# Summing eight modulation blocks over the partitions with split operands instead of native products

**Trace summary.** How to read it: one execution, slowest core, us unless ns; L and a number is a source line. 1 busy time by engine, 2 the same in 40 slices (tenths; PEclk the granted TensorE clock), 3 DMA queues, 4 the chain that set the end, 5 groups by cost and what they waited for, 6 DMA issues and landing times.

```text
span 1128.3 us, 15870 instructions
## 1 busy us (share of the span) xinstructions
PE 1074.3 (95%) x6008; PEld 924.0 (82%) x6009; DVE 711.2 (63%) x1022; ACT 478.4 (42%) x594; POOL 85.6 (8%) x108
## 2 busy tenths in 40 slices
PE   6899999999999999999999999989999999999994
PEld 1688989999999997777889978877888888878771
DVE  5899885511222114477775566587468888888828
ACT  1632121113243223332542120415568888888805
POOL 3000000000000000000011200010011121212030
PEclk9999999999999999999999999699999999999997
DMA  8755622212222262305430081443499999999772
GB/s 352 308 193 218 220 98 76 78 38 94 76 75 76 74 205 94 103 19 129 151 149 1 1 317 56 187 160 154 191 384 388 394 413 415 395 406 396 303 261 115
DMA packets 43601, 218.87 MB, mean 194 GB/s; under 512 B 3705, under 2 KB 19301, under 8 KB 31385
## 3 DMA queue, kind: packets, MB, share of 16 engines
q1 hardware_dynamic: 35721, 191.66, 44.6%
q0 software_dynamic: 4512, 14.90, 3.8%
q10 hardware_dynamic: 3316, 11.58, 2.7%
HBM read 196.56 MB, written 21.57 MB: 193 GB/s over the span
## 4 chain that ended last, share of the span: by engine, by line
PE 68%; DMA 11%; DVE 10%; ACT 4%; issue 4%; SPq 1%; POOL 0%; ACTq 0%; DVEq 0%; POOLq 0%
PE bank L1005 18%; PE bank L1007 17%; PE bank L1006 17%; DMA z<-w_gate_rows 6%; DMA z<-h_d,a_col 3%; PE bank L1148 2%; PE bank L996 2%; DMA z<-x_cols 2%; PE bank L1162 2%; DVE g_hl L1898 2%; ACT g_hl L874 1%; PE bank L1164 1%; PE bank L1305 1%; PE bank L1065 1%; PE bank L1339 1%
## 5 line engine op out<-in xcount | busy, mean ns | idle before, releaser
L1005 PE MATMUL bank<-hT_hi,w_hl 128*128 128x320 f32 x704 | 218.5, 310 | 0.0
L1006 PE MATMUL bank<-hT_lo,w_hl 128*128 128x320 f32 x704 | 217.6, 309 | 0.0
L1007 PE MATMUL bank<-hT_hi,w_hl 128*128 128x320 f32 x704 | 217.5, 309 | 0.0
L1465 DVE TENSOR_TENSOR w_hl<-r,w_hl 128x1024 fp32r<-128x1024 f32 x52 | 63.2, 1222 | 138.6 <-ACT w_hl L691 138.6
L1005 PEld LDWEIGHTS bank<-hT_hi,w_hl 128*128 128x128 f32 x704 | 132.1, 188 | 6.1 <-issue 6.0
L1006 PEld LDWEIGHTS bank<-hT_lo,w_hl 128*128 128x128 f32 x704 | 132.1, 188 | 0.0
L1007 PEld LDWEIGHTS bank<-hT_hi,w_hl 128*128 128x128 f32 x704 | 132.1, 188 | 0.0
L691 ACT ACTIVATE w_hl<-r 128x1024 fp32r<-128x1024 f32 x52 | 54.1, 1052 | 93.5 <-PE bank L1007 93.5
L1898 DVE TENSOR_TENSOR g_hl<-z,g_hl 128x2048 fp32r<-128x2048 f32 x32 | 72.0, 2287 | 21.8 <-ACT g_hl L874 21.8
L1898 DVE TENSOR_TENSOR d_hl<-z,d_hl 128x2048 fp32r<-128x2048 f32 x30 | 67.4, 2288 | 20.0 <-ACT d_hl L874 20.0
L1556 DVE SCALAR_TENSOR_TENSOR z<-z,cond 128x512 f32<-128x512 f32 x112 | 75.4, 738 | 0.0
(11 more groups left out here) (364 smaller groups left out, 2237.6 us busy)
## 6 DMA issues: line engine op xcount, KB each, us to landing
z<-w_gate_rows SPq DMA_DIRECT2D x16, 2048.0 KB, 11.4
z<-w_up_rows SPq DMA_DIRECT2D x16, 2048.0 KB, 11.4
z<-w_down_rows SPq DMA_DIRECT2D x16, 2048.0 KB, 10.7
r<-w_in_blocks SPq DMA_DIRECT2D x26, 1024.0 KB, 4.7
z<-w_ada_blocks SPq DMA_DIRECT2D x8, 2048.0 KB, 8.7
y_d<-r ACTq DMA_DIRECT2D x17, 512.0 KB, 11.3
y_d<-zeros SPq DMA_DIRECT2D x1, 4608.0 KB, 19.4
r<-w_ada_blocks SPq DMA_DIRECT2D x4, 1024.0 KB, 8.1
```

The source lines that it names most:

```text
L1005: MM(dst, sta(0), mov(0), start=start, stop=False)
L1006: MM(dst, sta(0), mov(1), start=False, stop=False)
L1007: return MM(dst, sta(1), mov(0), start=False, stop=stop)
L1465: V.tensor_tensor(w[:, f % 2, 1], raw[f // 2][:, :, (f % 2) * P:(f % 2 + 1) * P], w[:, f % 2, 0].bitcast(F32), ALU.subtract).then_inc(w_lo, 1)
```

**Timings so far.**

| | before |
|---|---|
| time, median of 3 runs | 1127.66 us (1127.31 to 1132.5) |
| the profiled execution | 1130.59 us, span 1128.3 us |
| granted TensorE clock, mean | 0.984 |
| TensorE busy | 1074.3 us (95%) |
| VectorE busy | 711.2 us (63%) |
| ScalarE busy | 478.4 us (42%) |
| GpSimd busy | 85.6 us (8%) |

**Task.**

```python
shift1, scale1, gate1, shift2, scale2, gate2 = split(mod, 6)      # each D_MODEL = 1024 wide
# mod = silu(cond) @ w_ada + b_ada, with cond = c_ctx (context) and c (latent): 2 rows x 6144
h = x * (1 + scale1) + shift1          # 128 context + 512 latent tokens: T = 640
z = h @ w_in + b_in                    # 1024 x 6672: q, k, v, o, Fourier channels, gates
A = bidirectional_mlstm(q, k, v, i, f) ; B = real(fft2(u))
x = LN(alpha * x + gate1 * ((sigmoid(g_a) * A + sigmoid(g_b) * B) @ w_out))
x = LN(alpha * x + gate2 * MoE(x * (1 + scale2) + shift2))
```

**Patch.** The native products of the late blocks are replaced. ScalarE copies the two accumulators of a block (128x1024) to a rounded part `acc_hi` (float32r), GpSimd subtracts it from the accumulators to give `acc_lo` in place, and TensorE sums both parts for both rows with four single-pass fp32r matmuls of 128x512. Their stationary operand is `pick_r`, 128x128 with ones in one column and zeros elsewhere, so the result fills a whole bank, of which rows 0 and 1 are used. ScalarE does its copy at the start of every even tile's step, ahead of that tile's move out of PSUM and of the next high part. `acc_hi` has one buffer. The semaphores `mb_full` are folded into `raw_full`.

```diff
+        acc_hi = at("acc_hi", [P, 2, 512], Z_AT + 4 * 10496)
+        acc_lo = [at(f"acc_lo{s}", [P, 2, 512], Z_AT + 4 * (19968 + 1024 * s)) for s in range(2)]
+        pick_r = at("pick_r", [P, 2, P], Z_AT + 4 * 11520)
...
-        mb_full = [sem(f"mb_full{s}") for s in range(2)]
+        mb_full, MB_SEEN = raw_full, 16 * N_ZB
...   GpSimd
+            pool.wait_ge(pool_setup, 11)
+            for m in range(LATE_ADA):
+                pool.wait_ge(late_hi, m + 3)
+                acc = zf[:, 19968 + 1024 * (m % 2):20992 + 1024 * (m % 2)].rearrange("p (c n) -> p c n", c=2)
+                nc.gpsimd.tensor_tensor(acc_lo[m % 2][:, :, :], acc, acc_hi[:, :, :].bitcast(F32), ALU.subtract).then_inc(late_lo, 1)
             pool.wait_ge(mod_ready, N_ADA + 1)
...   ScalarE
-            def z_block(b, last=False, fifth=False, gate=False):
+            def late_high(m, s):
+                act.wait_ge(ada_dve, 16 * m + 48)
+                if not (isinstance(m, int) and m == 0):
+                    act.wait_ge(late_mm, m)
+                A(acc_hi[:, :, :], zf[:, 19968 + 1024 * s:20992 + 1024 * s].rearrange("p (c n) -> p c n", c=2), ACT.Copy).then_inc(late_hi, 1)
+
+            def z_block(b, last=False, fifth=False, gate=False, late=False):
                 for f in range(4):
+                    if late and f % 2 == 0:
+                        late_high(2 * b + f // 2, f // 2)
                     act.wait_ge(z_mm, 4 * b + f + 1)
...
-            with act.Fori(0, 4) as i:
-                z_block(i)
+            for c in range(2):
+                A(pick_r[:, c, :], zeros[:, :], ACT.Copy).then_inc(act_chain, 1)
+            chain[0] += 2
+            act.wait_ge(act_chain, chain[0])
+            for c in range(2):
+                A(pick_r[:, c, c:c + 1], ones[:, 0:1], ACT.Copy).then_inc(late_hi, 1)
+            z_block(0, late=True)
+            with act.Fori(1, 4) as i:
+                z_block(i, late=True)
...   TensorE
             def reduce_late(m, s):
 
-                pe.wait_ge(ada_dve, 16 * m + 48)
+                pe.wait_ge(late_lo, m + 1)
                 for c in range(2):
-                    last = MM(bank[4 + s][0:2, :], pick[:, 2 * c:2 * c + 2], ada_acc[s][c], start=(c == 0), stop=(c == 1))
+                    MM(bank[4 + s][:, :], pick_r[:, c, :], acc_hi[:, c, :], start=(c == 0), stop=False)
+                    last = MM(bank[4 + s][:, :], pick_r[:, c, :], acc_lo[s][:, c, :], start=False, stop=(c == 1))
                 last.then_inc(late_mm, 1)
```

More of the change, by code:

```diff
@@ L274, in build @@
         late_mm = sem("late_mm")
+        late_hi = sem("late_hi")
+        late_lo = sem("late_lo")
         wgate_hi = sem("wgate_hi")
@@ L1700, in masked @@
                 d = q % 2
-                dve.wait_ge(mb_full[q % 2], 16 * (q // 2) + 16)
+                dve.wait_ge(mb_full[q % 2], MB_SEEN + 16 * (q // 2) + 16)
                 V.tensor_tensor(md.rearrange("p (b t) -> p b t", b=NL), mb[q % 2].rearrange("p (b t) -> p b t", b=NL),
```

**After the run.** Run time went up by 0.81%.

The changed kernel took 1136.59 us (median of 8 runs, 1134.64 to 1144.28) against 1127.92 us before (8 runs, 1127.31 to 1132.5): a ratio of 1.0081, 95% interval 1.0052 to 1.0110. It is 8.7 us slower. The forecast was 1128.0 us, in a range of 1124.5 to 1132.5. Five of the eight runs after took 1134.6 to 1137.3 us, the other three 1140.7 to 1144.3 us at a lower mean clock (0.975 to 0.978); no trace shows what sets these three apart.

A forecast was written before the change was run, and what follows sets the result against it. TensorE set the pace at 16.09 us a round; after the change VectorE's 15.9 us loop would. About 1 us gained over seven rounds was to cancel a first sum 2.7 us late, partly won back: 1128.0 us, range 1124.5 to 1132.5.

The forecast's parts named there:

- TensorE's share: Late-block stretch: four fp32r products take about 0.95 us, so TensorE alone needs 15.15 us for two tiles, 0.93 us less.
- VectorE's loop: Late-block rounds: 13.73 us of work plus 2.2 us from ScalarE's order make 15.9 us, only 0.2 us under 16.09.
- the sum for the likeliest case: Late-block stretch: about 1 us gained over seven rounds and the first round's loss cancel, within 1.5 us either way.
- the strongest way to the other side: Late-block rounds: GpSimd's 3.1 us passes slow VectorE by 0.8 us a round, giving 1134 us; slower by over 0.5%: 0.16.
- the first sum: First late round: after copy (1.05 us) and subtraction (3.1 us) TensorE starts 2.7 us late, part won back later.
- the last round: End of the late blocks: it has no accumulation and hides the rest behind the high part it waits for anyway.

**Why the prediction was wrong.**

**The main cause.** The change is slower because GpSimd's subtraction and VectorE's passes with two operands in SBUF can't run side by side, and the subtraction falls on the path that had become the longest. After a block of accumulations VectorE waits 2.1 us for ScalarE's copy, move and high part; then it splits the next weight tile (subtracts the rounded high part from it), and just there GpSimd is subtracting, so the split takes 2.15 us instead of 1.20. That is some 0.94 us behind each of the eight blocks, 7.5 us in all. With the subtraction cut to a sixteenth of its width and all else kept, the splits took 1.2 us again and the stretch in question, from the first accumulation pass of the late blocks to the second move of the V tiles (the tiles worked behind them), fell from 151.5 to 144.2 us, by 7.3 us. That kernel took 1127.5 us, 0.9970 of the kernel before measured beside it; the changed one took 1136.6 us, 1.0081 of it. (The kernel before took 1127.9 us beside the changed one and 1130.0 to 1130.6 us beside the experiments, so it is the ratios that compare.)

**TensorE's share was right.** The forecast put four fp32r products at 0.95 us in place of 1.88 us, and TensorE's own round (two tiles and a late sum) at 15.15 us. Where nothing else stood in the way (short subtraction, copy moved behind the high part), the round was 15.00 us against 16.09.

**VectorE's loop was right as far as it went.** The forecast said that ScalarE's program order would chain copy, move and high part into VectorE's loop and make it 15.9 us. With the short subtraction, and ScalarE's order as in the change, the round was 15.85 us in the mean. ScalarE's copy in the same place, but with the native products kept, left the kernel at 1130.65 us (0.9991 to 1.0025 of before), since 15.9 us is still under TensorE's old 16.09.

**The step that failed** is the sum for the likeliest case: it counted GpSimd's pass only as time until TensorE may sum, and nothing for what the pass does to VectorE. The slowing stood in the forecast only as the strongest way to the other side, at 0.8 us a round and 1134 us, within a chance of 0.16 for slower. It was 0.94 us a round. With it the loop is 13.73 us of work, 2.16 us of wait for ScalarE and 0.94 us of slowing, 16.83 us, which is the measured 16.84, and 0.75 us over the round before. In this part of the kernel before no row could show it, since GpSimd was idle there from 60 to 180 us. But the trace of before shows it later, beside the very GpSimd passes from which the forecast scaled the length of the subtraction (GpSimd first, then VectorE):

```profile
590.87 1.95 POOL L635 TENSOR_TENSOR z<-z 128x640 f32<-128x640 f32 x1 [5.08 <-DVE z L1848]
632.81 1.95 POOL L635 TENSOR_TENSOR z<-z 128x640 f32<-128x640 f32 x1 [8.54 <-DVE z L1848]
...
566.35 1.22 DVE L1809 TENSOR_TENSOR wa_lo<-r,wa_hi 128x1024 fp32r<-128x1024 f32 x1
591.31 2.60 DVE L1809 TENSOR_TENSOR wa_lo<-r,wa_hi 128x1024 fp32r<-128x1024 f32 x1
625.28 0.81 DVE L1835 TENSOR_TENSOR merged_lo<-z,merged_hi 128x640 fp32r<-128x640 f32 x1
633.25 2.19 DVE L1835 TENSOR_TENSOR merged_lo<-z,merged_hi 128x640 fp32r<-128x640 f32 x1
```

A subtraction of the same shape as the split takes 1.22 us with GpSimd idle and 2.60 us beside it, ending 1.09 us after GpSimd's pass; the smaller one goes from 0.81 to 2.19 us. So the price could have been read before the change was run. And that VectorE closes the loop was the forecast's own finding, so any slowing of it had to show in full.

The Trainium skill has the rule: its page "SBUF — State Buffer", section "Who interferes with whom", says that a VectorE instruction with two SBUF inputs contends with a GpSimd instruction that reads SBUF, that the contention is an exclusive lock, and that the order of issue decides who is blocked. For the split the trace agrees: issued 1.32 us after GpSimd's pass, it took 2.15 against 1.20 us. Where GpSimd itself was held, it doesn't fit the order of issue: a pass that the profile dates from 80.40 us still waited when accumulations began at 82.08 us, and there the trace decides. With the measured slowing as the likeliest case the forecast would have been 1128 us and seven or eight times 0.94 us, an estimate of about 1135 us.

**The ends of the stretch.** The 9.0 us add up: the first sum comes 17.81 us after the first accumulation pass instead of 15.60 (+2.2; the forecast said 2.7 us late, with 3.1 us for a subtraction that took 2.38), seven rounds take 117.17 instead of 112.60 us (+4.6), the V tiles begin 3.21 us after the last sum starts instead of 2.48 (+0.7), and the last 1.5 us go to TensorE's clock. In the change's trace it stood at half, 1.2 GHz, from 189 to 192 us, behind waits of 1.38 and 2.02 us that framed the last sum, and 15 products of the V tiles stood 0.21 us apart instead of 0.12, which makes 1.4 us:

```profile
187.00:189.00 2.00, 0.75 (x6) 0.76 (x7) 2.00 (x5) 0.16 (x1) 0.00 (x0) 0.97 0.03 8
189.00:191.00 2.00, 2.00 (x11) 2.00 (x11) 2.00 (x2) 0.00 (x0) 0.00 (x0) 0.50 0.73 225
191.00:193.00 2.00, 2.00 (x14) 2.00 (x14) 1.97 (x3) 0.00 (x0) 0.00 (x0) 0.68 1.01 369
193.00:195.00 2.00, 2.00 (x19) 2.00 (x19) 1.96 (x4) 0.00 (x0) 0.00 (x0) 1.00 0.91 385
```

(The rows are those windows of the changed kernel: length, busy time of TensorE, weight loads, VectorE, ScalarE and GpSimd, clock, DMA.) The forecast had set the last round down as hidden, and had no term for the clock. In the two traces of before the clock stays at full speed through this stretch.

**What the placement could have given.** With ScalarE's copy behind the high part and TensorE's sum one tile later, the same split sums made the kernel 1125.1 us, 0.9925 to 0.9970 of before. With only the copy moved it was 1131.7 us (0.9993 to 1.0038): GpSimd's second pass, issued just ahead of a run of VectorE accumulations, lasted 7.93 us, TensorE waited 5.33 us for it, and its clock stood at 1.2 GHz for 6.7 us, 4.5 of them behind the wait.

**What stays open.** The run with the short subtraction came out at 0.9970 of before, 3.4 us faster, while its stretch is 1.1 to 1.7 us longer than in the two traces of before. The tail that no kernel changed varied between 389.9 and 397.4 us over the eight traces, which is enough for that, but what sets it was not looked into. For the same reason the 9.1 us between the changed kernel's median and that of the short subtraction are shown for the 7.3 us of the stretch alone. And it is open what decides when a held GpSimd pass gets its turn.

**What to carry to other kernels.**

Before work is given to GpSimd, look at what VectorE does in the microseconds in which it will run: beside a VectorE pass with two SBUF operands one of the two waited, 0.94 us a split here, and since VectorE closed the loop that wait was paid in full. Look for the same pair of engines elsewhere in the trace of before: here it showed the price. And if GpSimd's work comes just ahead of a long run of such VectorE passes, expect that GpSimd may be the one that waits, here up to 8 us in place of 2.4. An engine that works in program order should do the step that another one waits for first and the new, unhurried step behind it; here that order and one tile of slack at the consumer made the difference between 8.7 us lost and some 6 us won. Set what a change adds on the second engine against that engine's slack: VectorE had 2.4 us a round, and the change wanted 3.1 (2.16 for the wait, 0.94 for the split).

**What the runs showed of the hardware.**

- VectorE and GpSimd hold each other up in both directions. VectorE's split of 128x1024 went from 1.20 to 2.15 us when it was issued during a GpSimd subtraction. A GpSimd subtraction of 64 elements a partition went from 0.41 to 5.23 us when it was issued during a split with eight VectorE passes without a gap behind it. VectorE's tensor_scalar pair, whose passes read one large tensor in SBUF and a column, went from 0.86 to 2.43 us as well, so it isn't only passes with two tensors that are held.
- In the traces looked at, the held GpSimd pass got its turn when VectorE moved a tile out of PSUM (at 69.96 us with the short subtraction, the pass ended at 70.21; at 86.06 and 85.96 us with the whole one, it ended at 88.33 and 88.31). A small add that reads PSUM, at 80.69 and 80.59 us, and the tensor_scalar pair behind it had not given it a turn in the latter two.
- TensorE's clock fell to 1.2 GHz during waits of 4.44 and 5.33 us, and also where single waits were only 1.4 to 2.8 us: behind 1.38 and 2.02 us around one sum, behind 2.75 us, and behind 1.75 us. Half speed then lasted 3.4 us in the last three and 6.7 to 6.8 us in the first two. Between 66 and 184 us of the changed kernel it stayed at 2.4 GHz through seven waits of 0.82 to 1.58 us.
